# A layer's first gather interleaved with the first expert pair's gate and up product

**Trace summary.** How to read it: one execution, slowest core, us unless ns; L and a number is a source line. 1 busy time by engine, 2 the same in 40 slices (tenths; PEclk the granted TensorE clock), 3 DMA queues, 4 the chain that set the end, 5 groups by cost and what they waited for, 6 DMA issues and landing times.

```text
span 1634.8 us, 19685 instructions
## 1 busy us (share of the span) xinstructions
PE 1594.3 (98%) x7997; PEld 891.8 (55%) x7997; DVE 384.0 (23%) x827; ACT 300.3 (18%) x600; POOL 69.0 (4%) x88
## 2 busy tenths in 40 slices
PE   8999999999999999999999999999999999999995
PEld 6878868574333353343348788585733333333331
DVE  2222221052122111222121232212521122122213
ACT  1022011122122111112120230121321111111211
POOL 2000020020000000000020000201100000000000
PEclk9999999999999999999999999999999999999998
DMA  9246444459999999999993373317899999999995
GB/s 347 87 170 241 139 150 155 180 203 373 421 402 422 421 412 395 421 421 418 413 393 125 126 261 129 134 73 289 316 421 420 421 422 421 421 421 421 420 414 241
DMA packets 113515, 509.96 MB, mean 312 GB/s; under 512 B 8450, under 2 KB 16772, under 8 KB 70932
## 3 DMA queue, kind: packets, MB, share of 16 engines
q1 hardware_dynamic: 112864, 508.59, 77.9%
q0 software_dynamic: 224, 0.12, 0.0%
q10 hardware_dynamic: 340, 0.02, 0.0%
HBM read 507.64 MB, written 1.05 MB: 311 GB/s over the span
## 4 chain that ended last, share of the span: by engine, by line
PE 88%; SPq 5%; DMA 3%; DVE 2%; ACT 1%; issue 1%; DVEq 0%; ACTq 0%
PE work L814 40%; PE work L1258 23%; PE work L1300 12%; SPq L616 5%; PE moe_sum L1202 4%; PE work L1153 4%; DMA arena<-in_w_up 3%; PE work L1285 1%; PE moe_sum L1132 1%; PE moe_sum L1194 1%; PE work L1160 1%; DMA ring<-in_w_xk 0%; PE work L861 0%; PE work L967 0%; PE work L990 0%
## 5 line engine op out<-in xcount | busy, mean ns | idle before, releaser
L1258 PE MATMUL work<-ring,arena 128*64 128x512 f32 x1472 | 339.3, 594 | 3.8 <-DMA ring<-in_w_up 3.8
L814 PE MATMUL work<-XT,ring 128*128 128x256 f32 (+1 forms) x1408 | 280.6, 360 | 1.3 <-DVE arena L1837 1.3
L814 PEld LDWEIGHTS work<-XT,ring 128*128 128x128 f32 x1408 | 247.6, 190 | 32.7 <-issue 3.0
L1258 PEld LDWEIGHTS work<-ring,arena 128*64 128x64 f32 x1472 | 107.9, 137 | 211.7 <-issue 202.3
L1300 PE MATMUL work<-ring,hidden 128*64 128x512 f32 x736 | 168.1, 598 | 2.1 <-DVE hidden L2046 2.1
L1258 PE MATMUL work<-arena 128*64 128x512 f32 x576 | 141.4, 593 | 2.3 <-DMA arena<-in_w_up 2.3
L2053 DVE TENSOR_TENSOR out_lo<-work,out_hi 128x512 fp32r<-128x512 f32 x128 | 88.5, 692 | 230.6 <-ACT out_hi L1571 230.6
L814 PE MATMUL work<-ring,arena 128*128 128x512 f32 (+1 forms) x336 | 140.4, 577 | 0.0
L2042 DVE SCALAR_TENSOR_TENSOR hidden<-hidden,slot_gate,work 128x256 f32<-128x256 f32 x64 | 30.8, 481 | 414.3 <-ACT hidden L1565 414.3
L1571 ACT CAST out_hi<-work 128x512 fp32r<-128x512 f32 x128 | 75.1, 587 | 236.4 <-PE work L1300 236.4
L814 PEld LDWEIGHTS work<-ring,arena 128*128 128x128 f32 x336 | 63.7, 190 | 71.7 <-issue 65.1
(11 more groups left out here) (229 smaller groups left out, 1273.9 us busy)
## 6 DMA issues: line engine op xcount, KB each, us to landing
ring<-in_w_gate SPq DMA_DIRECT2D x92, 1024.0 KB, 14.7
ring<-in_w_up SPq DMA_DIRECT2D x92, 1024.0 KB, 17.4
ring<-in_w_down SPq DMA_DIRECT2D x92, 1024.0 KB, 15.7
arena<-in_w_down SPq DMA_DIRECT2D x36, 1024.0 KB, 15.5
arena<-in_w_gate SPq DMA_DIRECT2D x36, 1024.0 KB, 14.7
arena<-in_w_up SPq DMA_DIRECT2D x36, 1024.0 KB, 17.4
ring<-in_w_in SPq DMA_DIRECT2D x28, 1024.0 KB, 13.2
ring<-in_w_mix_out SPq DMA_DIRECT2D x8, 1024.0 KB, 12.9
```

The source lines that it names most:

```text
L814: mm = pe.matmul(dst, a, b, start=(k == 0), stop=(k == len(pairs) - 1))
L1258: mm = pe.matmul(work[0][rows, :], gathered_pair(b, c, k)[:, rows], w, start=(c == 0), stop=(c == KC - 1))
```

**Starting point.**

- median of 3 runs: 1637.28 us (1636.06 to 1637.48)
- profiled execution, its own time: 1636.6 us
- its span in the profile: 1634.8 us
- TensorE (PE) busy: 1594.3 us, 98%
- weight load (PEld) busy: 891.8 us, 55%
- VectorE (DVE) busy: 384.0 us, 23%
- ScalarE (ACT) busy: 300.3 us, 18%
- HBM read: 507.64 MB, 311 GB/s over the span
- chain that ended last: PE 88%, SPq 5%, DMA 3%, DVE 2%, ACT 1%

**Reference program.**

```python
def experts(args):
    xt, gt = args
    hid = jax.nn.silu(jnp.einsum('btd,edf->btef', xt, w_gate)) * jnp.einsum('btd,edf->btef', xt, w_up)
    return jnp.einsum('btef,efd->btd', hid * gt[..., None], w_down)
...
shared = (jax.nn.silu(x @ ws_gate) * (x @ ws_up)) @ ws_down
return routed + shared
```

**Patch.** TensorE issues the first three gather chunks; then, behind each of the first five chunks of the first pair's gate and up product, one more gather chunk. Behind the sixth chunk of the product come the gate transposes, into bank 2 (`LEAD_GATES`) in place of bank 0, which now holds the product. TensorE's wait for the copy of `gated` moves to just before the first gather that reuses bank 2. ScalarE and VectorE take `gated` after their last chunk in place of after their second one. The order of the gather in a repeated round is kept.

```diff
@@ tensor
-                gather_first(snap(pe, base * 2))
+                pe.wait_ge(sel_ready, snap(pe, base * 2 + (l + 1)))
+
+                def gather_next(c):
+
+                    if c >= 3:
+                        pe.wait_ge(gather_ready[(c - 3) % 2], snap(pe, base * 2 * (KC // 2) + ((c - 3) // 2 + 1)))
+                    gather(c, FIRST_BANKS[c % 3])
+
+                for c in range(3):
+                    gather_next(c)
...
                             if c % (KC // 2) == KC // 2 - 1:
                                 mm.then_inc(gate_up_done, 1)
+                            if j == 0 and q == 0 and c + 3 < KC:
+                                gather_next(c + 3)
+                            if j == 0 and q == 0 and c + 3 == KC:
+                                pe.wait_ge(gather_ready[1], snap(pe, batch * (KC // 2) + 3))
+                                pe.wait_ge(sel_gate_ready, snap(pe, batch + (l + 1)))
+                                transpose_gated(LEAD_GATES)
...
                             gather(2 * k, 3)
+                            if j == 0 and q == 0:
+                                pe.wait_ge(gated_ready, snap(pe, batch + 1))
                             gather(2 * k + 1, 2)
@@ scalar
-                def gather_first(batch):
+                def gather_first(batch, leads=False):
...
-                        if c == 2:
-                            take_gated(0, snap(act, batch + 1))
+                        if c == (KC - 2 if leads else 2):
+                            take_gated(LEAD_GATES if leads else 0, snap(act, batch + 1))
...
-                gather_first(snap(act, base * 2))
+                gather_first(snap(act, base * 2), True)
@@ vector
-                def gather_first(batch):
+                def gather_first(batch, leads=False):
...
-                        if c == 3:
+                        if c == (KC - 1 if leads else 3):
                             take_gated(0, snap(dve, batch + 1))
...
-                gather_first(snap(dve, base * 2))
+                gather_first(snap(dve, base * 2), True)
```

More of the change, by code:

```diff
@@ L61 @@
 FIRST_BANKS = (3, 1, 2)
+LEAD_GATES = 2
 RING_USES = 3 * BODY_PAIRS // UNITS
```

**Predicted.** The prediction took TensorE to bound the kernel where the change acts. About 3 us passed on in layer 0 and 1.7 in layer 1 gave +4.7 us, so 1642.0 us, range 1638.5 to 1643.8.

**After the run.** Run time stayed within half a per cent, up by 0.47%.

The changed kernel takes 1644.12 us in the median of 6 runs (1643.48 to 1645.49), the kernel before 1637.15 us (1635.64 to 1637.63): a ratio of 1.0047, 95% interval 1.0037 to 1.0057, or 7.0 us slower. The spans of the two profiled executions are 1642.2 and 1634.8 us.

What follows compares the result with a forecast made beforehand.

Steps and rivals of the forecast that it cites:

- Where the wait arises, and how long it is: TensorE, after the first gate and up product, waits about 2.3 us for VectorE's sel before the next batch's gather.
- the five switches between gather and product: On TensorE, alternating gather chunks with the first pair's product chunks costs 0.15 to 0.25 us per switch, 1 us in all.
- the waits on the gather's copies: TensorE's short waits on copies during the gather, which the change removes: under 1 us a layer.
- Layer 0 passes about 3 us on: Layer 0's delay reaches its end, about 3 us, because transfers follow TensorE at a later gap.
- Layer 1: 1.7 us were forecast: Layer 1 adds 1.7 us, as its first transfers start earlier and the queue sets that end.
- the strongest way to be not slower: Weight queue, first units free about a microsecond earlier, sets both layers' ends; delay vanishes: 1637.5 us; same 0.22, faster 0.08.

**Why the prediction was right on the wait and too small in its sum.**

The prediction was 1642.0 us, 4.7 us slower, with a range up to 1643.8; the measured time is 1644.12 us, 7.0 us slower.

The main cause of the measured outcome is the order of work that the change forces on VectorE. The gate transposes come behind six chunks of the product, so their copy, its two consumers and nine small operations, all ahead of the next batch's `sel` on VectorE, end 2.3 us after TensorE has finished the product. TensorE waits 2.27 us in layer 0 and 2.37 us in layer 1, and in layer 0 its clock falls behind the wait. With the same alternation on TensorE and only VectorE's order changed, so that `sel` is in time, the kernel took 1638.55 us, 1.9 us slower than the kernel before: about 5.1 of the 7.0 us are gone. With the wait alone put into the kernel before, it took 1643.32 us, 6.7 us slower than without.

Point by point (a lag is how much later a step ends than in the kernel before, counted in layer 0 from the start of the shared expert, in layer 1 from the start of the first gather):

- Where the wait arises, and how long it is: right. About 2.3 us were forecast, 2.27 and 2.37 us measured. The dearer switches of the next point put off the transposes and the end of the product alike, so they left this difference as it was.
- What the five switches between gather and product cost: too small. They were put at 0.15 to 0.25 us each, 1 us in all. A gather chunk and a product chunk together took 0.68 + 1.01 = 1.69 us in the alternation, against 0.50 + 0.88 = 1.38 us in long runs, so 0.31 us a pair. From the first gather to the product's end layer 0 took 13.36 us in place of 11.86, 1.50 us more where the forecast had 0.76. With `sel` in time, a lag of 1.59 us at the end of the first pair's down product was left there.
- What the change saves: the waits on the gather's copies, put at under 1 us a layer and given no term in the sum. They were 0.20 us in layer 0 and 0.77 + 0.21 us in layer 1. So even without the wait for `sel` the alternation cost more than it saved: the lags at the first pair's down product were then 1.59 and 0.56 us.
- "Layer 0 passes about 3 us on": this is the step that failed. It passed on 5.67 us. The sum had the wait and the switches (0.76 + 2.3 = 3.06), but gave no term to what a wait does to the work that follows: the granted clock averaged 0.55 over the first 2.9 us of the first pair's down product, which took 5.35 us in place of 3.65. With that, 1.50 + 2.27 + 1.70 = 5.47 us, against a measured lag of 5.43 at the end of this down product. Of the 2.4 us that the forecast lacked there, the clock makes 1.70 and the dearer switches 0.74. That the wait did it, and not the alternation, is shown from both sides: with the alternation and without the wait the clock stayed at 1.00, and with the wait and without the alternation it fell in both layers.
- Layer 1: 1.7 us were forecast, 2.09 measured. The lag was 2.86 us behind the first pair's down product, and 0.77 us of it were taken up before the layer's last product, which starts 0.04 us after the last of its weights have landed.
- That the weight queue would absorb the delay, named as the strongest way to be not slower: it didn't. Against the shared expert's start its first refill was issued 0.9 us earlier, but the second 1.5 us later, and the third came only with the late down product; from 390 to 394 us the queue moved 16 GB/s in place of 403.

The fall of the clock is what "TensorE: Matmul & The Clock Gate" in the Trainium skill (section "What's actually happening") describes: the array runs at one of two rates, 2.4 or 1.2 GHz, by how busy it has been lately. The trace agrees on the rates: 1.00 through the gather behind the wait, and 0.50 from 388 to 390 us.

One thing stays open: why the clock fell in layer 0 of the changed kernel and not in layer 1, behind waits of 2.27 and 2.37 us, the same in two traces, while the wait alone, 2.26 and 2.34 us, brought it down in both.

**What to carry to other kernels.**

Before work is moved on the engine that sets the pace, follow what the moved piece feeds on the other engines, in their program order, to the next thing the first engine waits for: a few small operations (1.8 us here) that cost nothing in a gap become a wait when the gap closes. Count for a wait of TensorE not only its length but also the slower clock that may follow it (1.7 us behind 2.3 us here). An alternation of two kinds of matmul has a price of its own, 0.31 us a pair here, 1.55 us for five of them, which must be less than the waits it hides; here these were 0.2 us in layer 0 and 1.0 us in layer 1.

**What the runs showed of the hardware.**

A single wait of 2.3 us was enough to halve TensorE's clock for some 3 us, and the fall came after the wait, when TensorE was at work again: in layer 0 of the changed kernel a whole gather ran at 1.00 in between. (A wait of 0.52 us ahead of the down product lies between them; the kernel before has it too, and its clock stays at 1.00 there. With the wait alone put in, the clock fell in layer 0 before that second wait, within the gather.) Nearly equal waits, 2.27 and 2.37 us, fell out differently, and did so alike in two executions. With the nine small operations moved ahead, waits for `sel` of 0.46 and 0.54 us left the clock at 1.00 in both layers of the one execution traced.
